# Output rows finished block by block, first turns between them, and the feed-forward's token sums made in one piece in SBUF

## The chip, the cores and the metric

The kernel runs on one core of a Trainium2 chip. The metric is device time in microseconds (us) of one launch; the time before is the median of three runs.

## The reference

Two transformer blocks in sequence on 1024 tokens of 1024 features in float32. The parts that the change touches are the output product of each block's mixer, its residual and norm, and the feed-forward behind it:

```
x = x + rms_norm(merged @ w_o, norm_mix_post)                      # stage D
h = rms_norm(x, norm_ffn_pre)
f = (silu(h @ w_ffn_gate) * (h @ w_ffn_up)) @ w_ffn_down           # stage E
...
h = h + mix @ w_out                                                # stage G
h = h + conv_ffn(rmsnorm(h, norm_ffn_g), w_up, conv_w, conv_b, w_down)   # stage H
return rmsnorm(h, norm_final_g)
```

## The kernel before

The kernel is written per engine: each stage A to H has a function for each engine's queue (`pe_D`, `act_D`, `dve_D`, `sp_D`, `pool_D` and so on), the order in a function is the order on the engine, and semaphores tie the queues together. Every float32 operand is split into a high part (rounded, made by ScalarE with a copy) and a low part (the remainder, made by VectorE with a subtraction), and a product is three matmuls: high with high, low with high, high with low.

Stages D and G (`pe_rows`, `act_rows`, `dve_rows`) multiply 1024 token rows by a 1024x1024 weight. Tokens are eight blocks of 128; the first half (blocks 0 to 3) and the second half (4 to 7) each take the eight 128-row pieces of the weight in turn, and with each piece the four blocks of the half, six matmuls of 512 columns a block, in PSUM banks 0 to 7. ScalarE splits the pieces (`split_H`, L332), VectorE makes their low parts (`split_L`, L337). A finished block of y is copied out by ScalarE (`act_copy`, L1765); in D alone y is normed (`act_stats`, L1795 and L1798, then VectorE's L1821 and L1823); VectorE adds the residual (`dve_x`, L1833), ScalarE takes its squares (`act_x`, L1807 and L1810), and VectorE norms it to h (`dve_h`, L1841). Blocks 0 to 3 are through this while the second half's rows run.

Then each block of h is turned so that features lie on partitions, which the feed-forward needs: TensorE transposes eight tiles (`to_feature_pe`, L438), ScalarE copies them out as the high part hH (`act_turn`, L450) and VectorE makes the low part hL (`dve_turn`, L455). The order around this is written by hand. On TensorE `pe_turn` turns blocks 0 to 3 behind the last row, and then puts the first 24 matmuls on tokens 0 to 511 (`first_tiles`, L1913) in pieces of 12 between the turns of 4 to 7, with small filler matmuls (`keep_busy`, L362) ahead of a turn. On ScalarE and VectorE `tail` does the turns 0 to 3, then for each of blocks 4 to 7 its residual and norm and the turn of the block before.

Stages E and H (`pe_ffn`, `act_ffn`, `dve_ffn`, `pool_ffn`, `sp_ffn`) compute 22 tiles of 128 hidden columns for gate and up. Tile 0 is done the plain way (`first_tiles` for tokens 0 to 511 and 512 to 1023). Tiles 1 to 21 are done with seven quarter products in place of eight ("quarters" 0 to 6, twelve matmuls each, L2541), which need sums of weight blocks (made by GpSimd in E, L2175 to L2180; loaded from DRAM in H) and four sums of token quarters S1 to S4. With x1 and x2 the two feature halves of tokens 512 to 1023, and the same of tokens 0 to 511 kept in S3 and S4, `dve_turn` makes the token sums block by block for blocks 4 to 7: four subtractions of 512 columns (L463, L465, L467, L468), of which two read x1 or x2 from PSUM. ScalarE makes the high parts of the sums (`sums_H`, L2256), VectorE the low parts (`sums_low`, L2384); the weights' quarters have the same pair (`high`, L2269, and `low`, L2388). VectorE subtracts the finished quarter products (`tile_sum`, L2435). In H a convolution over tokens stands between (`taps`, L2374 and L2378). The load of a tile's weights waits until quarter 6's low part of the tile before is made. The load of tile 1's weights waits for `ffn_memory_free`: all eight turned blocks split and the residual stored.

Of the kernel before, what the change touches and what calls it, by code (L numbers as in the profile page):

```python
# [27 lines left out]
ALU = mybir.AluOpType  # L28
# [40 lines left out]
def build(nc, a, out):  # L69

    ctx = ExitStack()
    with ctx:
# [145 lines left out]
        SHARED["token_sums"] = {"D": 16, "G": 16}  # L218
# [205 lines left out]
        def turn_bank(tag, c):  # L424

            return 2 * (c % 2) + (0 if tag == "E" and c < 4 else 4)

        def to_feature_pe(e, tag, hn, b):
# [3 lines left out]
            if b >= 6 and tag in "DG":  # L432
                e.wait_ge(sem("token_sums"), since(tag, "token_sums", 4 * (b - 5) - 1))
# [10 lines left out]
        def act_turn(e, tag, b):  # L444
            e.wait_ge(sem("block_transposed"), since(tag, "block_transposed", b + 1))
            if tag in "DG":
                e.activation((S3 if b < 4 else S1)[:, :, b % 4 * P:(b % 4 + 1) * P], turned(tag, b)[:, 0:4, :], ACT.Copy)
                if b < 4:
                    e.activation(S4[:, :, b * P:(b + 1) * P], turned(tag, b)[:, 4:8, :], ACT.Copy)
            e.activation(hH[:, :, b * P:(b + 1) * P], turned(tag, b), ACT.Copy).then_inc(sem("block_H"), 1)  # L450

        def dve_turn(e, tag, b):
# [1395 lines left out]
        def tail(block, turn):  # L1848

            for b in range(4):  # L1850
                turn(b)
            block(4)
            for b in range(5, NB):
                block(b)
                turn(b - 1)
            turn(NB - 1)

        def act_rows(e, tag, U0, bufs, y_norm):
            def block(b):
                act_block(e, tag, b, b // 4 * 4, b // 4 * 4 + 4, bufs, None, y_norm)  # L1860

            for n in range(2 * KT):
                if n or tag != "D":
                    split_H(e, U0 + n + 1)
                if n == KT:
                    for b in range(4):
                        act_copy(e, tag, b, bufs, U0)
                if KT < n <= KT + 4:
                    block(n - KT - 1)
            for b in range(4, NB):  # L1870
                act_copy(e, tag, b, bufs, U0)
            split_H(e, U0 + 2 * KT + 1)
# [1578 lines left out]
```

## Time and profile before

| | us |
|---|---|
| median of 3 runs (lowest, highest) | 3072.98 (3068.73, 3077.15) |
| the profiled execution | 3069.26 |
| its span in the trace | 3067.5 |
| PE busy | 2912.4 (95%) |
| DVE busy | 1898.6 (62%) |
| ACT busy | 1316.8 (43%) |
| POOL busy | 702.7 (23%) |

PE is TensorE, DVE VectorE, ACT ScalarE, POOL GpSimd and SP the queue that issues most loads. Busy shares are means over stages with different limits. The chain is the work that ended last, followed back from the last instruction; on a timeline each row is one instruction or a run of like ones, with its start from the beginning of the span, its duration, and in brackets the idle time of the engine before it and what ended it. Instructions of one engine overlap a little, so start to start is shorter than the duration.

### The profile page before, as it was taken

How to read it: one execution, taken by the hardware profiler on the slowest of the kernel's cores; microseconds unless marked ns; L12 is line 12 of the kernel's file. 1: busy time of each engine (PE TensorE's matmuls, PEld its weight loads, DVE VectorE, ACT ScalarE, POOL GpSimd, SP SyncE). 2: the span in 40 equal slices, each digit the busy share in tenths (PEclk: the TensorE clock that was granted, in tenths of full speed). 3: DMA queues.
4: the chain of work that ended last, by engine and by line, in shares of the span. 5: the costliest groups of instructions: out<-in, count | busy, mean ns of one | idle time of the engine just before them, and what ended most of it. 6: DMA issues, size and time to landing. Idle time of an engine off the chain costs nothing.

```text
span 3067.5 us, 41157 instructions
## 1 busy us (share of the span) xinstructions
PE 2912.4 (95%) x14905; PEld 2383.7 (78%) x14905; DVE 1898.6 (62%) x2692; ACT 1316.8 (43%) x2136; POOL 702.7 (23%) x659
## 2 busy tenths in 40 slices
PE   8999999999989998999999999999989899999998
PEld 6777787787777777788778887778867777777887
DVE  3546566566576647666766575455663766778656
ACT  3541351451452445333224554465654544444544
POOL 3211131131141001333664001234430000033300
PEclk9999999999999999999999999999989899999999
DMA  4246355345443552555457764657765333476865
GB/s 137 78 147 130 128 142 158 105 150 129 125 126 80 214 206 97 141 157 156 162 187 267 256 201 148 152 175 176 192 202 154 114 119 120 126 232 214 301 220 195
DMA packets 333205, 499.85 MB, mean 163 GB/s; under 512 B 19170, under 2 KB 214512, under 8 KB 333056
## 3 DMA queue, kind: packets, MB, share of 16 engines
q1 hardware_dynamic: 276064, 298.16, 30.4%
q0 software_dynamic: 51184, 182.90, 21.5%
q10 hardware_dynamic: 5808, 16.79, 1.9%
q8 instruction: 95, 1.56, 0.2%
q14 instruction: 54, 0.44, 0.0%
HBM read 390.77 MB, written 199.29 MB: 192 GB/s over the span
## 4 chain that ended last, share of the span: by engine, by line
PE 66%; DVE 17%; ACT 6%; DMA 5%; issue 4%; POOL 1%; DVEq 0%; SPq 0%; ACTq 0%
PE PS L674 20%; PE PS L2541 13%; PE PS L2561 13%; PE PS L380 5%; PE PS L1507 2%; DVE gate_up L2435 2%; DMA w_raw<-in_w_ffn_up 2%; DVE w_L L2388 1%; PE PS L1401 1%; PE PS L1473 1%; PE PS L1390 1%; PE PS L3231 1%; PE PS L3218 1%; DVE hidden L2415 1%; DVE silu_out L2415 1%
## 5 line engine op out<-in xcount | busy, mean ns | idle before, releaser
L674 PE MATMUL PS<-hH,w_H 128*128 128x512 f32 x1072 | 452.3, 422 | 27.1 <-DVE w_L L337 14.3
L674 PE MATMUL PS<-hH,w_L 128*128 128x512 f32 x1072 | 425.5, 397 | 0.0
L674 PE MATMUL PS<-hL,w_H 128*128 128x512 f32 x1072 | 423.2, 395 | 0.0
L337 DVE TENSOR_TENSOR w_L<-w_raw,w_H 128x1024 fp32r<-128x1024 f32 x107 | 131.4, 1231 | 215.6 <-ACT w_H L332 215.5
L674 PEld LDWEIGHTS PS<-hH,w_H 128*128 128x128 f32 x1072 | 206.4, 193 | 72.5 <-issue 13.7
L674 PEld LDWEIGHTS PS<-hH,w_L 128*128 128x128 f32 x1072 | 204.0, 190 | 46.0
L674 PEld LDWEIGHTS PS<-hL,w_H 128*128 128x128 f32 x1072 | 205.7, 192 | 35.5 <-issue 1.7
L2541 PE MATMUL PS<-hH,fast_w 128*128 128x512 f32 x672 | 226.3, 397 | 2.4 <-DVE fast_w L2388 2.4
L2541 PE MATMUL PS<-sums,w_H 128*128 128x512 f32 x672 | 213.7, 400 | 9.4 <-DVE gate_up L2435 9.3
L2541 PEld LDWEIGHTS PS<-sums,w_H 128*128 128x128 f32 x672 | 125.7, 190 | 46.4 <-DVE gate_up L2435 14.2
L332 ACT ACTIVATE w_H<-w_raw 128x1024 fp32r<-128x1024 f32 x107 | 113.2, 1058 | 111.6 <-PE PS L380 110.1
L688 ACT ACTIVATE unit_staged<-PS 128x512 f32<-128x512 f32 x100 | 59.8, 601 | 235.0 <-PE PS L674 209.3
L2838 POOL TENSOR_SCALAR prob<-prob,den_inverse 128x128 f32<-128x128 f32 (+3 forms) x64 | 110.3, 1723 | 219.6 <-DVE den_inverse L3048 219.2
L2388 DVE TENSOR_TENSOR fast_w<-w_raw,fast_w 128x512 fp32r<-128x512 f32 x84 | 121.3, 1444 | 54.7 <-ACT fast_w L2269 54.7
L2541 PEld LDWEIGHTS PS<-hH,fast_w 128*128 128x128 f32 x672 | 126.3, 188 | 36.9 <-ACT gate_up L2314 3.9
L2541 PE MATMUL PS<-hH,w_H 128*128 128x512 f32 x336 | 133.8, 398 | 7.9 <-DVE gate_up L2435 7.8
L814 POOL TENSOR_TENSOR stick_kept<-stick_kept,stick_left 128x128 f32<-128x128 f32 (+7 forms) x64 | 77.2, 1206 | 275.7 <-DVE stick_left L1116 275.7
L2541 PE MATMUL PS<-sums,w_L 128*128 128x512 f32 x336 | 133.4, 397 | 0.0
L2541 PE MATMUL PS<-hL,fast_w 128*128 128x512 f32 x336 | 132.8, 395 | 0.0
L2541 PE MATMUL PS<-hL,w_H 128*128 128x512 f32 x336 | 132.1, 393 | 0.0
L2541 PE MATMUL PS<-hH,w_L 128*128 128x512 f32 x336 | 131.9, 392 | 0.0
L2541 PE MATMUL PS<-sums,fast_w 128*128 128x512 f32 x504 | 122.8, 392 | 0.0
(477 smaller groups left out, 6693.2 us busy)
## 6 DMA issues: line engine op xcount, KB each, us to landing
up_sums<-in_w_up POOLq DMA_DIRECT2D x24, 1408.0 KB, 10.3
w_raw<-in_w_in SPq DMA_DIRECT2D x62, 512.0 KB, 4.4
u_scratch<-unit_staged SPq DMA_DIRECT2D x50, 512.5 KB, 4.7
hidden_scratch<-hidden SPq DMA_DIRECT2D x44, 512.0 KB, 4.0
pair_sum<-hidden_scratch POOLq DMA_DIRECT2D x44, 512.0 KB, 4.9
pair_sums<-pair_sum POOLq DMA_DIRECT2D x22, 1024.0 KB, 5.5
turned_raw<-pair_sums SPq DMA_DIRECT2D x88, 256.0 KB, 3.3
turned_raw<-down_sums SPq DMA_DIRECT2D x88, 256.0 KB, 4.2
```

The costliest lines, as they stand in the source:

```text
L332: e.activation(wH[c % 2][:, :, :], raw[c % 2][:, :, :], ACT.Copy).then_inc(s_wH, 1)
L337: e.tensor_tensor(wL[c % 2][:, :, :], raw[c % 2][:, :, :], f32(wH[c % 2][:, :, :]), ALU.subtract).then_inc(s_wL, 1)
L380: mm = e.matmul(PS[:, bank + half, :], x[:, k, tok * P:(tok + 1) * P], w[:, half * HALF:(half + 1) * HALF], start=(first and j == 0), stop ...
L674: mm = e.matmul(PS[:, f.bank(o, half), :], w[:, k0 + k, :], x[:, k, half * HALF:(half + 1) * HALF], start=(k == 0 and j == 0), stop=(k == ...
L814: e.tensor_tensor(beta[s % 3][:, S - w:S], beta[s % 3][:, S - w:S], left[s % 2][:, S - w + 1:S + 1], ALU.mult).then_inc(sem("weights_writt ...
L1507: mm = e.matmul(PS[:, 2 + q, blk(j)], lhsT[:, 4 * q + j, :], rhs[:, 4 * q + j, :], start=True, stop=True)
L2388: e.tensor_tensor(b_slot(q, U0, 1), b_source(q, U0), f32(b_slot(q, U0, 0)), ALU.subtract)\
L2415: e.scalar_tensor_tensor(out=y[:, 1:S], in0=x[:, 0:S - 1], scalar=cvt[:, o + 1:o + 2], in1=y[:, 1:S], op0=ALU.mult, op1=ALU.add).then_inc( ...
L2435: e.tensor_tensor(out, x, y, ALU.add if op == "add" else ALU.subtract).then_inc(sem("fast_sum"), 1)
L2541: mm = e.matmul(PS[:, Q_BANK[q], :], w[:, k, :], x[:, k, :], start=(q in Q_FIRST and k == 0 and j == 0), stop=(k == 3 and j == 2), skip_gr ...
L2561: mm = e.matmul(PS[:, DOWN_BANK[q] + b, :], x[:, b * P:(b + 1) * P], w, start=(q in DOWN_FIRST and i == 0 and j == 0), stop=(i == NG - 1 a ...
L2838: e.tensor_scalar(prob[G % 3][:, 0:w], prob[G % 3][:, 0:w], inv_den[:, G % NA:G % NA + 1], None, ALU.mult)\
```

## The change

It does five things, in both D and G (and the stages E and H behind them):

1. `pe_rows`: the last two of the sixteen weight pieces are taken block by block (both pieces for block 4, then for 5, 6, 7) in place of piece by piece. Behind block 5 and behind block 6 stands the turn of block 0 and of block 1, each waiting for the copy of block 4 or 5 out of PSUM. Turns 0 to 3 use PSUM banks 0 to 3 in every stage.
2. `act_rows` and `dve_rows`: a new order written out by hand for the copies, norms, residuals and turns of the tail.
3. The token sums leave `dve_turn`. `act_turn` copies both feature halves of blocks 4 to 7 out (S1 and S2), and `dve_token_sums` makes the four sums with four subtractions of 2048 columns in SBUF, behind the last block and behind the low part of quarter 0.
4. `act_ffn` and `dve_ffn`: quarter 0's weights and tile 0's silu come ahead of the high parts of the sums.
5. `sp_ffn`: tile 1's weights are loaded as soon as tile 0's are split; only H's weight sums still wait for `ffn_memory_free`.

The diff, cut:

```
         def act_turn(e, tag, b):
             e.wait_ge(sem("block_transposed"), since(tag, "block_transposed", b + 1))
             if tag in "DG":
                 e.activation((S3 if b < 4 else S1)[:, :, b % 4 * P:(b % 4 + 1) * P], turned(tag, b)[:, 0:4, :], ACT.Copy)
-                if b < 4:
-                    e.activation(S4[:, :, b * P:(b + 1) * P], turned(tag, b)[:, 4:8, :], ACT.Copy)
+                e.activation((S4 if b < 4 else S2)[:, :, b % 4 * P:(b % 4 + 1) * P], turned(tag, b)[:, 4:8, :], ACT.Copy)
...
         def dve_turn(e, tag, b):
...
-            s1, s2, s3, s4 = (t[:, :, blk] for t in (S1, S2, S3, S4))
-            x1, x2 = turned(tag, b)[:, 0:4, :], turned(tag, b)[:, 4:8, :]
-            e.tensor_tensor(s1, s1, x2, ALU.subtract).then_inc(s, 1)
...
-            e.tensor_tensor(s2, s3, s1, ALU.subtract).then_inc(s, 1)
...
-            e.tensor_tensor(s3, x1, s3, ALU.subtract).then_inc(s, 1)
-            e.tensor_tensor(s4, s4, s2, ALU.subtract).then_inc(s, 1)
+        def dve_token_sums(e, tag):
+
+            done = sem("token_sums")
+            e.tensor_tensor(S3, S1, S3, ALU.subtract).then_inc(done, 1)
+            e.tensor_tensor(S1, S1, S2, ALU.subtract).then_inc(done, 1)
+            e.wait_ge(done, since(tag, "token_sums", 2))
+            e.tensor_tensor(S2, S2, S3, ALU.subtract).then_inc(done, 1)
+            e.wait_ge(done, since(tag, "token_sums", 3))
+            e.tensor_tensor(S4, S4, S2, ALU.subtract).then_inc(done, 1)
...
+            for n in range(2 * KT - 2):
                 for b in range(4):
...
+                    rows(n, b)
+            for b in range(4):
+                for n in (2 * KT - 2, 2 * KT - 1):
+                    rows(n, b)
+                between(b)
...
         def act_rows(e, tag, U0, bufs, y_norm):
...
+            copy(4)
+            stats(4)
+            copy(5)
+            stats(5)
+            turn(0)
+            copy(6)
+            x(4)
+            turn(1)
+            copy(7)
+            stats(6)
+            split(2 * KT)
+            split(2 * KT + 1)
+            x(5)
+            turn(2)
+            turn(3)
+            stats(7)
+            x(6)
+            turn(4)
+            x(7)
+            for b in range(5, NB):
+                turn(b)
...
         def pe_turn(e, tag, bufs, U1):
-            e.wait_ge(sem("y_copied"), since(tag, "y_copied", NB))
...
-            for b in range(4):
-                turn(b)
+            turn(2)
+            turn(3)
+            e.wait_ge(sem("y_copied"), since(tag, "y_copied", NB))
+            keep_busy(e, 6, 12)
             work(0)
...
+        def turned_behind_rows(e, tag, bufs):
+            def between(b):
+                if b in (1, 2):
+                    e.wait_ge(sem("y_copied"), since(tag, "y_copied", 4 + b))
+                    to_feature_pe(e, tag, bufs[3][:, b - 1, :], b - 1)
...
+            e.dma_start(rg[:, :, :], tile(w_first, c_first, 1)).then_inc(sem("fast_loaded"), 16)
             if summed:
+                e.dma_start(ru[:, 4:8, :], tile(w_second, c_second, 1)[:, 4:8, :]).then_inc(sem("stream_loaded1"), 16)
                 e.wait_ge(sem("weights_summed"), 16 * (DOWN_E_PARTS + UP2_PARTS))
-            ffn_memory_free(e, prev)
-            weights(1)
+                ffn_memory_free(e, prev)
+                for i in range(2):
+                    sums_loaded(i, 1)
+            else:
+                e.dma_start(ru[:, :, :], tile(w_second, c_second, 1)).then_inc(sem("fast_loaded"), 16)
...
-            sums_low(1, S2L, S2H, S2)
-            sums_low(2, S3L, S3H, S3)
+            low(0, 0, None)
+            dve_token_sums(e, prev)
             if conv:
                 taps(0, 0)
-            for q in range(5):
+            sums_low(1, S2L, S2H, S2)
+            low(1, 0, None)
+            sums_low(2, S3L, S3H, S3)
+            for q in range(2, 5):
                 low(q, 0, None)
```

How the instructions then stand, at the places of which the prediction speaks. ScalarE at the end of D, before, from block 4's copy on (L1765 copies y out, L332 splits weights, L447 to L450 are a turn, L1795 and L1798 the squares of y):

```order
L1765 ACTIVATE h_normalised<-PS 128x1024 [waits y_done] x3
L1765 ACTIVATE h_normalised<-PS 128x1024 [waits w_unit_used]
L332 ACTIVATE w_H<-w_raw 128x1024 [waits w_unit_used,w_raw_loaded1]
L447 ACTIVATE ffn_sum<-PS 128x4x128 [waits block_transposed]
L449 ACTIVATE x_res_e<-PS 128x4x128
L450 ACTIVATE hH<-PS 128x8x128
L447 ACTIVATE ffn_sum<-PS 128x4x128 [waits block_transposed]
L449 ACTIVATE x_res_e<-PS 128x4x128
```
The turns of blocks 0 to 3 stood in a row behind the copies, ahead of any squares.

ScalarE there now (line numbers are the changed file's; L1764 copies, L1794 and L1797 take the squares of y, L445 to L447 are a turn, L1806 the squares of x):

```order
L1764 ACTIVATE h_normalised<-PS 128x1024 [waits y_done]
L1794 ACTIVATE junk_d,sum_squares<-h_normalised 128x1024 [waits squares,squares2,y_copied]
L1797 ACTIVATE std<-sum_squares,eps 128x1 [waits squares]
L1764 ACTIVATE h_normalised<-PS 128x1024 [waits y_done]
L1794 ACTIVATE junk_d,sum_squares<-h_normalised 128x1024 [waits squares,squares2,y_copied]
L1797 ACTIVATE std<-sum_squares,eps 128x1 [waits squares]
L445 ACTIVATE ffn_sum<-PS 128x4x128 [waits block_transposed]
L446 ACTIVATE x_res_e<-PS 128x4x128
L447 ACTIVATE hH<-PS 128x8x128
L1764 ACTIVATE h_normalised<-PS 128x1024 [waits y_done]
L1806 ACTIVATE junk_d,sum_squares<-x_new 128x1024 [waits squares,squares2,x_new]
L1809 ACTIVATE std<-sum_squares,eps 128x1 [waits squares2]
```
Squares now stand between the copies, and the first turn behind two of them.

VectorE where E begins, before, from block 7's low part on (L455 is the low part of a turn, L463 to L468 block 7's token sums, L2384 low parts of the sums, L2388 low parts of weights):

```order
L455 TENSOR_TENSOR hL<-PS,hH 128x8x128 [waits block_H]
L463 TENSOR_TENSOR x_res_e<-x_res_e,PS 128x4x128
L465 TENSOR_TENSOR ffn_sum<-ffn_sum,x_res_e 128x4x128 [waits token_sums]
L467 TENSOR_TENSOR ffn_sum<-PS,ffn_sum 128x4x128 [waits token_sums]
L468 TENSOR_TENSOR x_res_e<-x_res_e,ffn_sum 128x4x128
L2384 TENSOR_TENSOR sums<-ffn_sum,sums 128x2048 [waits x_stored1,sums_H,x_stored0,block_L]
L2384 TENSOR_TENSOR sums<-ffn_sum,sums 128x2048 [waits sums_H]
L2388 TENSOR_TENSOR fast_w<-w_raw,fast_w 128x512 [waits fast_H]
```
One block's sums stood behind its own low part, and the low parts of the sums came next.

VectorE there now (L452 a turn's low part, L2449 low parts of weights, L457 to L462 the token sums, L2445 low parts of the sums):

```order
L452 TENSOR_TENSOR hL<-PS,hH 128x8x128 [waits block_H] x3
L2449 TENSOR_TENSOR fast_w<-w_raw,fast_w 128x512 [waits x_stored1,fast_H,x_stored0,block_L]
L457 TENSOR_TENSOR ffn_sum<-x_res_e,ffn_sum 128x2048
L458 TENSOR_TENSOR x_res_e<-x_res_e,ffn_sum 128x2048
L460 TENSOR_TENSOR ffn_sum<-ffn_sum 128x2048 [waits token_sums]
L462 TENSOR_TENSOR x_res_e<-x_res_e,ffn_sum 128x2048 [waits token_sums]
L2445 TENSOR_TENSOR sums<-ffn_sum,sums 128x2048 [waits sums_H]
L2449 TENSOR_TENSOR fast_w<-down_raw,fast_w 128x512 [waits fast_H]
```
The sums of one block became those of all four, and quarter 0's low part now stands ahead of them.

## Rows read from the trace of the kernel before

**Rows 1.** The page, part 4: shares of the whole chain by engine.
```profile
PE 66%; DVE 17%; ACT 6%; DMA 5%; issue 4%; POOL 1%; DVEq 0%; SPq 0%; ACTq 0%
```

**Rows 2.** Chain, D to E: start us, us, what.
```profile
1142.91 28.28 PE PS L380 x120
...
1211.65 1.14 DVE hL L455
```

**Rows 3.** Timeline of ACT, D's last turns: start, us, engine, line, operation, shape, idle before.
```profile
1171.21 1.02 ACT L1765 ACTIVATE h_normalised<-PS 128x1024 f32<-128x1024 f32 x1 [0.37 <-PE PS L380]
1172.13 1.05 ACT L332 ACTIVATE w_H<-w_raw 128x1024 fp32r<-128x1024 f32 x1
1173.42 0.60 ACT L447 ACTIVATE ffn_sum<-PS 128x512 f32<-128x512 f32 x1 [0.24 <-PE PS L438]
...
1175.30 0.62 ACT L447 ACTIVATE ffn_sum<-PS 128x512 f32<-128x512 f32 x1
...
1182.51 1.07 ACT L1795 ACTIVATE junk_d<-h_normalised 128x1024 f32<-128x1024 f32 x1
...
1183.90 1.04 ACT L1795 ACTIVATE junk_d<-h_normalised 128x1024 f32<-128x1024 f32 x1
```

**Rows 4.** Timeline of DVE, D to E.
```profile
1161.17 1.23 DVE L337 TENSOR_TENSOR w_L<-w_raw,w_H 128x1024 fp32r<-128x1024 f32 x1 [4.38 <-ACT w_H L332]
...
1214.75 0.68 DVE L468 TENSOR_TENSOR x_res_e<-x_res_e,ffn_sum 128x512 f32<-128x512 f32 x1
1217.59 5.59 DVE L2384 TENSOR_TENSOR sums<-ffn_sum,sums 128x2048 fp32r<-128x2048 f32 x2 [2.16 <-ACT sums L2256]
1223.11 1.77 DVE L2388 TENSOR_TENSOR fast_w<-w_raw,fast_w 128x512 fp32r<-128x512 f32 x1
...
1233.34 0.68 DVE L2388 TENSOR_TENSOR w_L<-w_raw,w_H 128x512 fp32r<-128x512 f32 x1
```

**Rows 5.** Timeline of PE, D to E.
```profile
1183.95 0.50 PE L1913 MATMUL PS<-hH,w_H 128*128 128x512 f32 x1 [1.56 <-DVE hL L455]
...
1189.58 1.70 PE L362 MATMUL PS<-ident 128*128 128x128 f32 x14
...
1191.90 0.47 PE L1913 MATMUL PS<-hH,w_H 128*128 128x512 f32 x1
...
1248.42 0.77 PE L2541 MATMUL PS<-hH,w_H 128*128 128x512 f32 x1 [5.17 <-DVE gate_up L2435]
```

**Rows 6.** Windows: span, us, busy us (count) of PE, PEld, DVE, ACT, POOL, PE clock, DMA, GB/s.
```profile
1189.60:1200.00 10.40, 10.40 (x71) 9.31 (x70) 10.19 (x13) 7.08 (x14) 1.60 (x3) 1.00 0.60 202
...
1248.40:1253.40 5.00, 4.98 (x12) 3.98 (x13) 2.37 (x4) 1.15 (x2) 0.00 (x0) 0.53 0.00 0
...
2410.50:2424.70 14.20, 12.62 (x49) 10.03 (x49) 10.40 (x12) 8.58 (x8) 0.00 (x0) 0.89 0.49 131
2424.70:2436.00 11.30, 8.83 (x36) 6.61 (x36) 10.40 (x13) 7.52 (x9) 0.00 (x0) 1.00 0.05 20
```

**Rows 7.** Timeline of POOL, first two tiles of E.
```profile
1218.88 2.16 POOL L2175 TENSOR_TENSOR down_raw<-w_raw 128x512 f32<-128x512 f32 x1 [16.74 <-DMA w_raw<-in_w_ffn_up]
...
1241.23 1.30 POOL L2175 TENSOR_TENSOR down_raw<-w_raw 128x512 f32<-128x512 f32 x1
...
1245.41 1.71 POOL L2180 TENSOR_TENSOR down_raw<-w_raw,down_raw 128x512 f32<-128x512 f32 x1
```

**Rows 8.** Chain, G to H.
```profile
2325.96 43.82 PE PS L380 x192
...
2382.53 7.51 PE PS L1913 x24
...
2409.38 1.14 DVE hL L455
...
2415.29 4.50 DVE sums L2384 x2
...
2436.05 21.14 PE PS L2541 x84
```

More of the change, by code:

```diff
@@ L1846, in act_block, with stats, x @@
                       lambda i: act_x(e, tag, i, bufs, min(i + 2, end) if y_norm else 0))
[L1848 to L1862 removed]
+        def act_rows(e, tag, U0, bufs, y_norm):
+            copy = lambda b: act_copy(e, tag, b, bufs, U0)
+            turn = lambda b: act_turn(e, tag, b)
+            split = lambda n: split_H(e, U0 + n)
+            def stats(b):
+                if y_norm:
+                    act_stats(e, tag, b, bufs, None, b // 4 * 4)
+            def x(b):
+                act_x(e, tag, b, bufs, min(b + 2, b // 4 * 4 + 4) if y_norm else 0)
+            for n in range(2 * KT - 1):
@@ L1863, in act_rows @@
                 if n or tag != "D":
-                    split_H(e, U0 + n + 1)
+                    split(n + 1)
                 if n == KT:
                     for b in range(4):
-                        act_copy(e, tag, b, bufs, U0)
+                        copy(b)
+                if n == KT + 1:
+                    stats(0)
                 if KT < n <= KT + 4:
[L1869 to L1872, printed above, removed]
@@ new lines, in act_rows @@
+            stats(5)
[16 more added lines that the diff above has]
+                turn(b)
+        def dve_rows(e, tag, U0, bufs, y_norm):
+            x = lambda b: dve_x(e, tag, b, bufs, None, y_norm)
+            h = lambda b: dve_h(e, tag, b, bufs)
+            turn = lambda b: dve_turn(e, tag, b)
+            split = lambda n: split_L(e, U0 + n)
+            for n in range(2 * KT - 1):
@@ L1881, in dve_rows @@
                 if n or tag != "D":
-                    split_L(e, U0 + n + 1)
+                    split(n + 1)
+                if n == KT + 1:
+                    x(0)
                 if KT < n <= KT + 4:
-                    block(n - KT - 1)
-            split_L(e, U0 + 2 * KT + 1)
-            tail(block, lambda b: dve_turn(e, tag, b))
+                    if n < KT + 4:
+                        x(n - KT)
+                    h(n - KT - 1)
+            x(4)
+            x(5)
+            turn(0)
@@ L1888, in pe_turn @@
+            h(4)
+            turn(1)
+            x(6)
+            split(2 * KT)
+            split(2 * KT + 1)
+            h(5)
+            turn(2)
+            turn(3)
+            x(7)
+            h(6)
+            turn(4)
+            h(7)
+            for b in range(5, NB):
+                turn(b)
         def pe_turn(e, tag, bufs, U1):
-            e.wait_ge(sem("y_copied"), since(tag, "y_copied", NB))
             turn = lambda b: to_feature_pe(e, tag, bufs[3][:, b, :], b)
             work = lambda i: first_tiles(e, tag, U1, 0, i // 2, 4 * (i % 2))
-            for b in range(4):
-                turn(b)
+            turn(2)
@@ L1906, in first_tiles @@
             if k0 == 0:
-                if u == 0:
+                if u == 0 and half:
                     keep_busy(e, 2 * u + half, 12)
```

81 lines of the change are left out of this document (40 added, 41 removed).

## The prediction

> **What bounds the kernel now.** I read first the page's chain of work that ended last [rows 1]: TensorE carries 66% of it, VectorE 17%, ScalarE 6%, so the question for each edit is whether TensorE gets its next work sooner. The change touches the two places where a pass over output rows (stage D, stage G) hands over to a feed-forward (E, H), so I next read the chain there [rows 2]: the last rows end at 1171.2 (1142.91 + 28.28), and the last turned block is split at 1212.8 (1211.65 + 1.14); TensorE's last long wait ends at 1248.42, and from there it has no gap [rows 5, 6]. I call the instant at which block 7 is split T. Then the timelines: ScalarE [rows 3], VectorE [rows 4], TensorE [rows 5] and GpSimd [rows 7], the windows [rows 6] for busy time and granted clock, and the chain of the second hand-over [rows 8], where T is 2410.5 and TensorE runs on from 2436.05. The reader is to see three spans at each place: rows' end to the first tiles (1183.95 and 2382.53), first tiles to T, and T to the start of the unbroken run.
>
> **Span 1, to the first tiles.** They wait for the split of block 3. What changes: turns 0 and 1 go between the rows, and ScalarE gets the copies of blocks 4 to 7 and half of their squares ahead of turns 2 and 3. TensorE first. A group of six matmuls is 6 x 0.2333 (28.28 / 120 [rows 2]) = 1.4 us. The last two weights are 48 matmuls, 11.2 us, so they begin at 1160.0. Done block by block, the second of them is wanted after 1.4 us, but its low half is ready only at 1162.4 (1161.17 + 1.23 [rows 4]); before, it was wanted at 1165.6. That is a new wait of 1.0 us. Block 5 then ends at 1162.4 + 3 x 1.4 = 1166.6, and ScalarE has from there, in its written order up to turn 3: three copies (1.02 each, 0.92 from start to start), squares of blocks 5 and 6 and x-squares of 4 and 5 (four at 1.39, from 1182.51 to 1183.90), two weight splits (1.05) and four turns (1.88, from 1173.42 to 1175.30) [rows 3]: 2.8 + 5.6 + 2.0 + 7.5 = 17.9 us with nothing to wait for. It is done at 1184.5; VectorE's split and the signals add 1.4: first tiles at 1185.9, **2.0 us later** than now. VectorE's x and h steps of these blocks run beside it and hide behind ScalarE; the two turns between the rows cost TensorE 1.7 us there and save it 1.7 behind them. In G the squares of y do not exist, which takes 2.8 us off ScalarE; rows end at 2369.8 (2325.96 + 43.82 [rows 8]), and the same sum gives 2382.5, **as now**.
>
> **Span 2, first tiles to T.** Now 28.85 us in D (to 1212.8) and 28.0 in G, and on the chain stands VectorE, with the token sums of blocks 4 to 6 among its work: 2.65 us a block (from 1212.8 to 1214.75 + 0.68 for block 7, the same four instructions [rows 4]), 8 us per place. The change takes them out, and x and h of blocks 4 to 7 are finished by then. What is late next is TensorE itself: 48 matmuls (11.2), four times filler and turn (1189.58 to 1191.90, 2.32 [rows 5]) = 9.3, then ScalarE's turn 1.88, VectorE's split 1.23 and signals 0.4: 24.0 us. So of the 8 us taken from VectorE's queue at most 4.9 are won. ScalarE's turns there grow by one copy of 0.5 us; it has idle time, and only the last one (in the 1.88) counts. One thing is to be added. TensorE will have idled some 8 us ahead of the first tiles (turn 3's transposes end near 1178). In D it idled 1.56 us directly ahead of them and ran the 24 in 5.63 us; in G the 24 took 7.51 [rows 5, 8], which is 2.0 more. After an idle time of 5.17 us the granted clock was 0.53 of full speed for the next 5 us, the 1.2 GHz level for most of it [rows 5, 6]. I take 2.0 us at both places; the bounds are 0 (as in D now) and 5.6 (24 matmuls at half speed). So 26.0: T comes **0.85 us earlier** in D (+2.0 - 2.85) and **2.0 earlier** in G.
>
> **Span 3, T to the unbroken run.** TensorE has 48 matmuls of half 1 there, so the four sums on 2048 columns, now behind block 7 on VectorE, look covered; but what ends last is VectorE's own queue. In E the unbroken run starts 14.4 us after the low part of quarter 6 (1233.34 + 0.68 to 1248.42), because that low part frees the weights' buffers and the next tile's load, GpSimd's sums, the high parts and VectorE's low parts follow; nothing in this tail is edited. From T to the start of that low part are now 20.5 us. Removed: block 7's own sums (2.65) and the wait for ScalarE's two high copies of sums (1215.43 to 1217.59, 2.15), which the new order hides. Added: 0.75, because quarter 0's high part must come first (half as wide as the split of 1.05 us; an estimate with its signals), and four sums at 2.25 (two in 4.50 [rows 8]) = 9.0. That is +4.95 without any contention. GpSimd makes the weight sums of tile 1 beside it: undisturbed, four operations take 5.9 us (1241.23 to 1245.41 + 1.71); now the first took 2.16 in place of 1.30, and VectorE's first low part 1.77 in place of 0.68 [rows 4, 7]. The pair of 2048-column splits took 5.59 against 4.50 in H, where GpSimd does nothing, and three low parts (the first is the row at 1223.11) some 1.0 more each: VectorE lost 4.1 us. With the load moved ahead of the turns GpSimd starts at T and not at 1218.88, so its 5.9 us meet the token sums. The loss lies between 0 and 5.9; I take 5.1, as each of the four operations but the very first half second stands against a VectorE instruction that is ready. 5.1 - 4.1 = 1.0, so **+5.95 us** in E.
>
> The Trainium skill says in SBUF — State Buffer, section "Who interferes with whom", that a `tensor_tensor` with both inputs in SBUF and a GpSimd operation that reads SBUF exclude each other for a whole instruction. The pairs of lengthened rows just named agree with it. It speaks against this change, since two of a block's four old sums read an operand from PSUM and the new ones read only SBUF; by it the loss would be all 5.9 us, and the span +6.75 instead of +5.95.
>
> In H GpSimd has no sums to make. TensorE's unbroken run starts 25.5 us after T, when VectorE has done quarter 6 and the first tile sum. In these 25.5 us VectorE was busy 10.40 + 10.40 = 20.8 us [rows 6], and the rest it waited. Without block 7's sums 18.15, with the four new ones 27.15, with 0.95 ahead of them (quarter 0's high part and a small copy of columns) 28.1; the waits are gone, since ScalarE works ahead of VectorE now. **+2.6 us**.
>
> The early weight loads cost nothing: SP's queue holds only waits there. They bring GpSimd's early start and no more, since quarter 1's low part now stands behind the token sums on VectorE. The turn banks for stage A change no wait, and its rows have the same instructions: 0.
>
> **Sum.** E: -0.85 + 5.95 = +5.1. H: -2.0 + 2.6 = +0.6. Together **+5.7 us** on the profiled execution's 3069.26, so 3075.0. The median of the three runs, 3072.98, is 3.7 us higher; against that I predict **3078.7 us**. This is 0.19%, and a measurement of this kernel tells about 0.3% (9.2 us) from no change, so my forecast is "no change that can be told, on the slow side". Bounds of the unknown costs: contention -5.1 to +0.8, clock -4.0 to +7.2.
>
> **Rivals.**
> (a) The clock holds. If the first tiles run at full speed at both places, as D's do now, 4.0 us fall away: +1.7, or 3074.7. For it speaks D's 5.63 us, against it that the idle time grows fivefold and G's 7.51.
> (b) Slower, by the clock alone. The place is the half-0 tiles, cut into pieces of 12 by fillers and turns. If TensorE stays at the 1.2 GHz level through all 48 matmuls and not only the first ones, each further matmul costs 0.233 us; 24 more at two places are 11.2 us: +16.9, or 3089.9. It decides from 15 further slow matmuls on (3.5 us), where the sum passes 9.2. Against it stands the window from 1189.6 to 1200.0, the same mixture, at granted clock 1.00 [rows 6].
> The Trainium skill, TensorE: Matmul & The Clock Gate, section "Part 4: PE-mode transpose", says that transposes do not count as activity for the clock; by that, the fillers could not hold it, and (b) would be likelier. The window just named does not show that, though it does not exclude it after a longer idle time.
> (c) Faster: ScalarE is not the bound of span 1. If turns 2 and 3 are taken as soon as TensorE has them (1178), the first tiles come 5 us earlier at each place and without the idle time: -10 - 4 + 5.7 = -8.3, or 3064.7. Against it are the 17.9 us of written order, which leave no gap.
> (d) The change does not do what it says: excluded by the order of instructions; the sums do stand behind the last block.
>
> **How the numbers follow.** Forecast 0.60, (a) 0.20, (b) 0.13, (c) 0.07. The forecast lies 3.5 us below the 9.2 us bound; with the repeat runs 8 us apart I count 0.08 of its 0.60 beyond it. Slower: 0.13 + 0.08 = 0.21. Faster: half of (c), 0.04. Same: 0.75. The range takes (a) less some noise at its lower end and half of (b) at its upper: 3069 to 3086; outside are (c) and about half of (b).
>
> **What the changed profile would show.** Right: a wait of about 1 us on `w_L` inside the last rows; ScalarE without a gap from block 5's copy to turn 3; first tiles near 1186 and 2382.5 with a low granted clock; TensorE without gaps from there to turn 7; four 128x2048 subtractions behind the last split, stretched in E and 2.28 us in H; TensorE waiting ahead of quarters 1 and 3. Wrong: turns 2 and 3 taken early, or the unbroken run starting less than 39 us (E) or 27 us (H) after T.

## The result, and the profile after

| | before | after |
|---|---|---|
| median of 16 runs each, us (lowest, highest) | 3072.07 (3065.28, 3077.15) | 3078.46 (3071.13, 3087.57) |
| the profiled execution, us | 3069.26 | 3080.89 |
| its span, us | 3067.5 | 3079.2 |

The ratio of the runs is 1.0023, with a 95% interval of 1.0014 to 1.0032: 7 us slower, 4 to 10, which is 0.23% and within the 0.3% taken as no change. The two profiled executions lie 11.6 us apart, more than the runs do. The page's chain of after has nearly the same make-up as [rows 1]:

```profile
PE 66%; DVE 16%; ACT 6%; DMA 5%; issue 4%; POOL 1%; DVEq 0%; SPq 0%; ACTq 0%
```

The chain from D to E, and from G to H, where after answers to [rows 2, 8]:

```profile
1148.67 17.08 PE PS L380 x72
...
1168.20 4.48 PE PS L380 x18
...
1192.34 7.12 PE PS L1960 x24
...
1216.63 1.24 DVE hL L452
...
1257.81 5.47 PE PS L2605 x12
...
1280.55 9.51 PE PS L2605 x40
```

```profile
2336.37 32.94 PE PS L380 x144
...
2393.36 7.34 PE PS L1960 x24
...
2417.88 1.24 DVE hL L452
...
2447.07 10.09 PE PS L2605 x36
```

The last two weights of D begin at 1148.67 + 17.08 = 1165.75, against 1160.0 before. So 5.75 us of the 11.6 arise ahead of the first line that the change moves. They are no effect of it: the kernel x2 below has before's program up to there, and TensorE's row that stands at 1142.91 in before stands 6.4 us later in it:

```profile
1149.28 0.73 PE L380 MATMUL PS<-w_H,merged_H 128*128 128x512 f32 x2 [0.62 <-DVE w_L L337]
```

Eight others share after's program up to the row at 1168.20, and in them and after that row starts anywhere between 1164.85 and 1172.12. The trace is therefore read place by place. I measure on TensorE's timeline: from the end of the wait on `w_L` to the first tiles, from there to T (here the first matmul of half 1), and from T to the unbroken run. The rows on TensorE that set these marks, and their idle times, answer to [rows 5]:

```profile
1168.20 0.73 PE L380 MATMUL PS<-w_H,merged_H 128*128 128x512 f32 x2 [1.07 <-DVE w_L L337]
...
1192.34 0.79 PE L1960 MATMUL PS<-hH,w_H 128*128 128x512 f32 x1 [7.32 <-DVE hL L452]
...
1217.91 0.50 PE L1960 MATMUL PS<-hH,w_H 128*128 128x512 f32 x1 [2.04 <-DVE hL L452]
```

```profile
1257.81 0.77 PE L2605 MATMUL PS<-hH,w_H 128*128 128x512 f32 x1 [5.12 <-DVE gate_up L2499]
```

TensorE waits 1.07 us on `w_L`, idles 7.32 us ahead of the first tiles and 5.12 us ahead of the run. In D ScalarE, answering to [rows 3], has no bracket from block 5's copy to the end of turn 3, 17.9 us (first and last row):

```profile
1172.71 1.03 ACT L1764 ACTIVATE h_normalised<-PS 128x1024 f32<-128x1024 f32 x1 [0.27 <-PE PS L380]
...
1189.56 1.05 ACT L447 ACTIVATE hH<-PS 128x1024 fp32r<-128x1024 f32 x1
```

In G it has one, ahead of block 6's copy:

```profile
2379.83 1.03 ACT L1764 ACTIVATE h_normalised_g<-PS 128x1024 f32<-128x1024 f32 x1 [0.71 <-PE PS L380]
```

VectorE behind T, and GpSimd beside it, answering to [rows 4, 7]:

```profile
1218.65 1.13 DVE L2449 TENSOR_TENSOR fast_w<-w_raw,fast_w 128x512 fp32r<-128x512 f32 x1 [0.80 <-ACT fast_w L2324]
1219.71 3.36 DVE L457 TENSOR_TENSOR ffn_sum<-x_res_e,ffn_sum 128x2048 f32<-128x2048 f32 x1
1223.00 3.38 DVE L458 TENSOR_TENSOR x_res_e<-x_res_e,ffn_sum 128x2048 f32<-128x2048 f32 x1
1226.41 3.26 DVE L460 TENSOR_TENSOR ffn_sum<-ffn_sum 128x2048 f32<-128x2048 f32 x1
1229.71 2.29 DVE L462 TENSOR_TENSOR x_res_e<-x_res_e,ffn_sum 128x2048 f32<-128x2048 f32 x1
...
1242.66 0.68 DVE L2449 TENSOR_TENSOR w_L<-w_raw,w_H 128x512 fp32r<-128x512 f32 x1
```

```profile
1217.94 1.29 POOL L2230 TENSOR_TENSOR down_raw<-w_raw 128x512 f32<-128x512 f32 x1 [22.18 <-DVE hL L452]
1219.32 1.61 POOL L2232 TENSOR_TENSOR down_raw<-w_raw,down_raw 128x512 f32<-128x512 f32 x1
1220.88 3.34 POOL L2233 TENSOR_TENSOR down_raw<-w_raw 128x512 f32<-128x512 f32 x1
1224.19 3.33 POOL L2235 TENSOR_TENSOR down_raw<-w_raw,down_raw 128x512 f32<-128x512 f32 x1
```

Three of the token sums take 3.26 to 3.38 us and the last, with GpSimd done, 2.29; GpSimd's sums take 1.61 to 3.34 us beside them, against 1.28 to 1.30 where they come first or alone (x6). The rows take turns: from 1219.32 on, each ends a nearly fixed time behind the end of the other engine's, GpSimd's at 1220.93, 1224.22 and 1227.52, which is 1.14 to 1.15 us behind VectorE's, and VectorE's sums at 1223.07, 1226.38 and 1229.67, 2.14 to 2.16 us behind GpSimd's. So here one waits until the other's whole instruction is through. In H, where GpSimd does nothing, the sums take 2.29 us each (first row here, the other three read the same):

```profile
2420.48 2.29 DVE L457 TENSOR_TENSOR ffn_sum<-x_res_e,ffn_sum 128x2048 f32<-128x2048 f32 x1
```

All kernels in one table, in us from the profiled executions (a dash where no wait on `w_L` marks the start). The places come from one execution of each kernel, the ratio from all its runs, so the two need not agree to the microsecond; where they differ by more than a few, the text says so.

| kernel | D: to first tiles | to T | E: to the run | G: to first tiles | to T | H: to the run | ratio to before, 95% interval |
|---|---|---|---|---|---|---|---|
| before | – | 28.89 | 35.58 | – | 28.04 | 25.48 | 1 |
| after | 24.14 | 25.57 | 39.90 | 21.59 | 25.80 | 27.91 | 1.0023, 1.0014 to 1.0032 |
| x1 sums by block | 24.13 | 27.87 | 34.44 | 21.59 | 26.81 | 26.72 | 1.0003, 0.9995 to 1.0012 |
| x2 sums only | – | 24.22 | 39.84 | – | 25.97 | 27.90 | 1.0001, 0.9985 to 1.0016 |
| x3 GpSimd held | 24.14 | 25.51 | 41.06 | 21.59 | 25.89 | 27.91 | 1.0011, 0.9996 to 1.0026 |
| x4 fillers | 24.13 | 24.21 | 39.80 | 21.58 | 24.20 | 27.91 | 1.0000, 0.9990 to 1.0009 |
| x5 turns first | 18.05 | 25.81 | 39.90 | 17.91 | 25.79 | 27.91 | 0.9981, 0.9970 to 0.9993 |
| x6 GpSimd early | 24.12 | 27.05 | 36.39 | 21.56 | 25.82 | 27.90 | 1.0001, 0.9988 to 1.0014 |
| x7 combined | 18.05 | 25.83 | 35.97 | 17.91 | 25.80 | 27.25 | 0.9975, 0.9963 to 0.9987 |
| x8 few fillers | 18.05 | 25.68 | 37.61 | 17.92 | 22.14 | 27.25 | 0.9947, 0.9929 to 0.9964 |
| x9 best | 18.06 | 24.75 | 37.54 | 17.93 | 20.58 | 27.24 | 0.9952, 0.9935 to 0.9969 |

### The profile page after: what moved, and what is told of

The parts are those of the page before. It is cut to its first block, busy times and chain, and to the rows that moved or that the text cites. A ratio compares the mean times of both kernels' runs of the same rounds, so it can differ in the third digit from the quotient of the medians.

```text
span 3079.2 us, 41140 instructions
## 1 busy us (share of the span) xinstructions
PE 2920.1 (95%) x14905; PEld 2387.1 (78%) x14905; DVE 1896.7 (62%) x2668; ACT 1319.6 (43%) x2144; POOL 703.6 (23%) x659
## 4 chain that ended last, share of the span: by engine, by line
PE 66%; DVE 16%; ACT 6%; DMA 5%; issue 4%; POOL 1%; DVEq 0%; SPq 0%; ACTq 0%
PE PS L668 20%; PE PS L2605 12%; PE PS L2625 12%; PE PS L380 5%; PE PS L1501 2%; DVE gate_up L2499 2%; DMA w_raw<-in_w_ffn_up 2%; DVE w_L L2449 2%; PE PS L1467 1%; PE PS L1395 1%; PE PS L1384 1%; PE PS L3295 1%; PE PS L3282 1%; DVE hidden L2479 1%; DVE silu_out L2479 1%
## 5 line engine op out<-in xcount | busy, mean ns | idle before, releaser
L332 ACT ACTIVATE w_H<-w_raw 128x1024 fp32r<-128x1024 f32 x107 | 113.0, 1058 | 104.8 <-PE PS L380 78.3
L2449 DVE TENSOR_TENSOR fast_w<-w_raw,fast_w 128x512 fp32r<-128x512 f32 x84 | 119.6, 1423 | 53.6 <-ACT fast_w L2324 53.6
```

Source lines behind the costliest of these rows:

```text
L332: e.activation(wH[c % 2][:, :, :], raw[c % 2][:, :, :], ACT.Copy).then_inc(s_wH, 1)
L2449: e.tensor_tensor(b_slot(q, U0, 1), b_source(q, U0), f32(b_slot(q, U0, 0)), ALU.subtract)\
```

## The experiments

All edits are to the changed kernel, except x2. x7 has the edits of x5 and x6, x8 builds on x7 and x9 on x8; of these only what is new is shown. All code is cut, and cuts inside it are marked by dots.

**x1, the sums back, block by block.** The new row order, the early loads and the new order of the first tile stay; ScalarE's copy of S2 and the old waits go back with the sums.

```
 def dve_turn(e, tag, b):
     ...
+    e.tensor_tensor(s1, s1, x2, ALU.subtract)
+    ...
 def dve_ffn(...):
     low(0, 0, None)
-    dve_token_sums(e, prev)
```

> The changed kernel, but the token sums go back to VectorE block by block, behind each turned block, as in the kernel before. Theory (the price sits behind T, on VectorE's queue): first tiles to T stays at 25.5 to 26 us, since TensorE sets it and VectorE had 7.6 + 2.3 + 3.9 us of idle time there for 3 x 2.65 us of sums; T to the unbroken run falls from 39.9 to about 36 us in E and from 28.0 to about 26 us in H. Some 6 us less than the changed kernel, ratio to the kernel before 1.000 (0.999 to 1.001). Rival (the sums are the bound of span 2 wherever x and h stand): first tiles to T goes back to 28 to 29 us at both places, the gain behind T is given back, ratio about 1.002.

Measured: ratio 1.0003. T to the run fell by 5.5 us in E and 1.2 in H. T itself came 2.3 and 1.0 us later, and the idle time ahead of it reads 2.86 in place of 2.04 us:

```profile
1221.36 0.50 PE L1966 MATMUL PS<-hH,w_H 128*128 128x512 f32 x1 [2.86 <-DVE hL L455]
...
1255.80 0.77 PE L2609 MATMUL PS<-hH,w_H 128*128 128x512 f32 x1 [5.12 <-DVE gate_up L2503]
```

So VectorE's sums cost about 0.8 us ahead of T; the rest of D's 2.3 goes with the granted clock, which was 0.50 and 0.75 in the first and second 4 us of the tiles, where after has 0.63 and 1.00 (0.50 is the 1.2 GHz level, 1.00 the 2.4 GHz level). D's 27.87 us lie near the rival's 28, but more by the clock than by the sums. The theory holds in kind: the sums are cheaper ahead of T than behind it. Its size is less sure: the places are 3.3 us below the changed kernel, 4.7 without the slower clock in D, and the ratio 6.

**x2, the sums alone.** The kernel before with its own row order, with the change's S2 copy on ScalarE, its sums, its early loads and its order of the first tile. The core of it:

```
-            e.tensor_tensor(s1, s1, x2, ALU.subtract).then_inc(s, 1)
-            ...
+            low(0, 0, None)
+            dve_token_sums(e, prev)
```

> The kernel before with its own order of output rows, and only the token sums moved behind the last block, with the order of the feed-forward's first tile and the early loads that go with them. Theory: the first tiles stay where they are before (no 1.0 us wait on w_L, D's 24 matmuls in 5.6 us); first tiles to T falls from 28.9 to between 24 and 26 us in D and from 28.0 to 26 in G; T to the unbroken run is as in the changed kernel, 39.9 us in E and 28.0 in H. Sum -3 to -5, +4.3, -2, +2.4: between -0.3 and +1.7 us, ratio 1.000. Rival (x and h of blocks 4 to 7, still on VectorE there, hold T at 28 us by themselves): +6 us, ratio 1.002.

Measured: ratio 1.0001, and from the table -4.7, +4.3, -2.1 and +2.4 us, in all -0.1. Ahead of them the first tiles stand where they did in G and 0.9 us earlier in D (40.16 us behind the row at 1149.28; 41.04 in before). The theory holds. With x1 this shows how the change comes to its time. The new row order alone (x1) and the sums alone (x2) cost nothing that can be told; together they cost 7 us. In D the sums alone bring T 4.7 us nearer to the first tiles and the row order alone 1.0 nearer, but both together only 3.3: VectorE can be relieved only down to TensorE's own 24 us and a slow start, and the price behind T is paid in full.

**x3, GpSimd held back.**

```
     tile_loaded(1)
+    e.wait_ge(sem("token_sums"), since(prev, "token_sums", 4))
     weight_sums(0, None)
```

> The changed kernel, but GpSimd waits for the four token sums before its first weight sums in E. Theory A (only the token sums suffer): they take 2.28 us each, 9.1 in place of 12.3, and the unbroken run in E starts 36.5 us behind T in place of 39.9; ratio to the changed kernel -0.0011. Theory B, which I hold (a GpSimd sum costs VectorE its own time wherever the two meet): the token sums take 2.28 us, but the low parts behind them are stretched by about the same 3 us, and the unbroken run stands at 39 to 40.5 us; ratio to the kernel before unchanged at 1.002.

Measured: the token sums took 2.28 to 2.29 us each, and the run started 41.06 us behind T, 1.2 later than in the changed kernel. Theory A's number is far off, B's 39 to 40.5 just short, and neither had the reason. The first rows are VectorE's, the last is GpSimd's:

```profile
1223.12 2.28 DVE L457 TENSOR_TENSOR ffn_sum<-x_res_e,ffn_sum 128x2048 f32<-128x2048 f32 x1
...
1237.69 1.09 DVE L2450 TENSOR_TENSOR fast_w<-down_raw,fast_w 128x512 fp32r<-128x512 f32 x1 [3.22 <-ACT fast_w L2325]
1239.49 2.58 DVE L2446 TENSOR_TENSOR sums<-ffn_sum,sums 128x2048 fp32r<-128x2048 f32 x1 [0.72 <-ACT sums L2312]
```

```profile
1232.44 3.18 POOL L2230 TENSOR_TENSOR down_raw<-w_raw 128x512 f32<-128x512 f32 x1 [32.76 <-DVE x_res_e L462]
```

VectorE now waits 3.22 us for quarter 1's high part, which ScalarE makes from GpSimd's second sum. GpSimd's first took 3.18 us, because here VectorE came first: GpSimd's started beside a low part that VectorE had begun at 1232.18 and that kept its 2.28 us. The meeting at the token sums was traded for a wait. The ratio, 1.0011 with an interval of 0.9996 to 1.0026, tells the two theories neither from each other nor from this.

**x4, more fillers ahead of the first tiles.**

```
-    keep_busy(e, 6, 12)
+    keep_busy(e, 6, 60)
```

> The changed kernel with 60 in place of 12 filler transposes ahead of the first tiles (5.3 us more of them at 0.11 us each, into an idle time of 7.3 us in D and 5.5 in G). Theory (the idle time is what lowers the clock, any work on TensorE holds it): the first 24 matmuls go from 7.1 and 7.3 us to 5.6 at both places, T comes 1.5 and 1.7 us earlier, ratio 1.0013. Rival (transposes do not count as activity for the clock): the first 24 stay above 7 us, and fillers at half speed (0.21 us each) end some 3 to 5 us behind the split and delay the first tiles by that; ratio 1.003 to 1.005.

The fillers' row, the idle time behind it, and a window of 5.6 us from the first tiles, in x4 and then in after (the granted clock is the third figure from the end):

```profile
1183.98 6.71 PE L362 MATMUL PS<-ident 128*128 128x128 f32 x60
1192.78 0.50 PE L1960 MATMUL PS<-hH,w_H 128*128 128x512 f32 x1 [2.08 <-DVE hL L452]
```

```profile
1192.78:1198.40 5.62, 5.62 (x25) 4.60 (x26) 3.88 (x5) 0.98 (x3) 0.54 (x1) 1.00 0.51 162
2389.14:2394.75 5.61, 5.61 (x25) 4.59 (x26) 2.43 (x3) 0.05 (x1) 0.54 (x1) 1.00 0.24 97
```

```profile
1192.34:1197.94 5.60, 5.60 (x19) 4.51 (x20) 3.88 (x5) 0.97 (x3) 0.54 (x1) 0.74 0.49 156
2393.36:2398.96 5.60, 5.60 (x18) 4.49 (x19) 2.43 (x3) 0.05 (x1) 0.54 (x1) 0.70 0.23 94
```

The granted clock was 1.00 at both places in place of 0.74 and 0.70, and T came 1.4 and 1.6 us earlier. The theory holds and the rival falls: these fillers, transposes of an identity that the trace lists as matmuls, held the clock (in x9, 36 of them did so too). The ratio fell to 1.0000, more than the 3.0 us that the two places show; the rest isn't explained by them.

**x5, turns 2 and 3 first on ScalarE.** VectorE's order follows.

```
     copy(4); stats(4); copy(5)
-    stats(5)
     turn(0); copy(6)
-    x(4)
     turn(1)
+    split(2 * KT)
     copy(7)
-    stats(6); split(2 * KT); split(2 * KT + 1); x(5)
     turn(2); turn(3)
+    stats(5); x(4); stats(6); x(5); split(2 * KT + 1)
     stats(7); x(6); turn(4)
+    turn(5)
     x(7)
     ...
```

> The changed kernel with another order on ScalarE and VectorE alone: turns 0 to 3 ahead of the squares of blocks 4 to 7 (except the first), only the first of the two weight splits ahead of them, and x and h of blocks 5 to 7 behind turn 3. Theory (ScalarE's written order is the bound of span 1): four squares of 1.45 us and a split of 1.0 leave ScalarE's way to turn 3, so the first tiles come some 5.9 us earlier in D (18.2 us behind the end of the wait on w_L in place of 24.1) and 3.6 in G; TensorE's idle time ahead of them falls from 7.3 and 5.5 us to 1 to 2 and the first 24 matmuls take 5.6 us; first tiles to T is 24.2 us at both places, TensorE's own work; T to the unbroken run as in the changed kernel (39.9 and 27.9). Sum -12.7 us, ratio to the kernel before 0.998. Rival (x and h of blocks 5 to 7, now late on VectorE, hold T): first tiles to T goes up to 28 us or more and takes back 4 us or more per place, ratio 1.000 to 1.001.

Measured: the first tiles 6.1 and 3.7 us earlier, ratio 0.9981. ScalarE's order was the bound of span 1. But first tiles to T stayed at 25.8, not 24.2:

```profile
1189.35 0.50 PE L1962 MATMUL PS<-hH,w_H 128*128 128x512 f32 x1 [3.17 <-DVE hL L452]
...
1198.89 0.47 PE L1962 MATMUL PS<-hH,w_H 128*128 128x512 f32 x1 [1.39 <-DVE w_L L337]
```

In D TensorE waits 1.39 us for the second weight split, which I had moved too far back; in G the first 4 us ran at a granted clock of 0.57 though the idle time ahead was 3.23 us and no longer 5.54; in D, after 3.17 us, it was 1.00. A shorter idle time alone did not hold the clock there; x7, the same program up to D's first tiles, had 0.66 behind the same 3.17 us. The ratio meets the theory's 0.998 by luck: the places are 9.5 us below the changed kernel, where the theory had 12.7 and the ratio says 13.

**x6, GpSimd's sums early.**

```
     def pool_ffn(e, tag, prev, U0, parts):
-        ffn_memory_free(e, prev)
+        if tag == "H":
+            ffn_memory_free(e, prev)
         ...
         tile_loaded(1)
+        e.wait_ge(sem("block_transposed"), since(prev, "block_transposed", 5))
         weight_sums(0, None)
+        ffn_memory_free(e, prev)
```

> The changed kernel, but GpSimd makes its first four weight sums in E as soon as block 4's transposes are done and the weights are loaded, some 15 us ahead of T, in place of at T. Theory (the loss at the token sums is GpSimd's meeting with VectorE, and VectorE has idle time ahead of T): the token sums take 2.28 us each, nobody waits for GpSimd, and the unbroken run in E starts 36.4 us behind T in place of 39.9; ratio to the kernel before 1.0012. Rival (the meeting is only moved to VectorE's h and x steps ahead of T, or the next tile's load ends last anyway): T comes up to 3 us later or the run starts 39 to 40 us behind T, ratio unchanged at 1.002.

```profile
1204.23 1.28 POOL L2231 TENSOR_TENSOR down_raw<-w_raw 128x512 f32<-128x512 f32 x1 [7.72 <-PE PS L436]
1205.60 1.30 POOL L2233 TENSOR_TENSOR down_raw<-w_raw,down_raw 128x512 f32<-128x512 f32 x1
1206.85 1.28 POOL L2234 TENSOR_TENSOR down_raw<-w_raw 128x512 f32<-128x512 f32 x1
1208.08 2.29 POOL L2236 TENSOR_TENSOR down_raw<-w_raw,down_raw 128x512 f32<-128x512 f32 x1
```

```profile
1221.49 2.29 DVE L457 TENSOR_TENSOR ffn_sum<-x_res_e,ffn_sum 128x2048 f32<-128x2048 f32 x1
```

Measured: the run starts 36.39 us behind T, as expected to a tenth: 3.5 us is what GpSimd cost there. GpSimd's first three sums, with no token sum beside them, take 1.28 to 1.30 us each. T came 1.5 us later in D by the clock alone (0.50 and 0.74 in the first two 4 us). The ratio is 1.0001; its interval, 0.9988 to 1.0014, holds the expected 1.0012.

**x7, both, and quarter 0 without the wait for block 7's split** (on ScalarE; VectorE's `low` likewise).

```
-    ffn_memory_free(e, prev)
     ...
     high(0, 0, None)
+    ffn_memory_free(e, prev)
```

> Both edits together (turns first, GpSimd's sums early), and quarter 0's high and low part without the wait for block 7's split. Theory: the parts add up: -12.7 us, -3.5 us and -0.8 us at each of two places against the changed kernel, ratio to the kernel before 0.9965. Rival (with TensorE's bound the only one left in span 2, VectorE now holds x, h and GpSimd's meeting there): half of it, ratio 0.999.

Measured: 0.9975. The places give -9.8 us in D and E and -4.3 in G and H against after, 14.1 in place of 17.8. The 3.2 us by which x5 had been overrated at T are missing here too; the parts do add up, to within 0.5 us.

**x8, few fillers between the turns.**

```
-    keep_busy(e, turn_bank(tag, b), 14)
+    keep_busy(e, turn_bank(tag, b), 4)
```

> The combined kernel with 4 in place of 14 filler transposes ahead of each of turns 4 to 7. Theory (TensorE's own work is the bound of span 2): 4 x 10 x 0.11 = 4.4 us less work at each place, of which VectorE and ScalarE let through 1 to 4, ratio to the kernel before 0.994 to 0.996. Rival (the fillers hold the clock): TensorE idles, its clock falls, the 12 matmuls between the turns take 4 to 5 us in place of 2.8, and nothing is won or 2 to 6 us per place are lost, ratio 0.997 to 1.000.

Measured: 0.9947, within the theory's 0.994 to 0.996. In G T came 3.7 us earlier. In D it hardly moved, with a wait of 2.49 us for the weight split and 1.51 for block 7's h, and the run in E started 1.6 us later behind T than in x7. There the rival has its part: behind the wait the granted clock was 0.63 and 12 matmuls took 4.2 us in place of 2.8, and behind T it was 0.57, where x7 had 1.00:

```profile
1196.63 0.76 PE L1962 MATMUL PS<-hH,w_H 128*128 128x512 f32 x1 [2.49 <-DVE w_L L337]
```

```profile
1212.78:1216.78 4.00, 4.00 (x11) 3.13 (x12) 4.00 (x3) 0.00 (x0) 0.00 (x0) 0.57 0.00 0
```

In all the places are 2.2 us better than x7's and the ratio 8.6, so that the ratio's meeting the theory is partly luck: the two intervals touch, and the rest isn't explained by the places.

**x9, fillers ahead of the first tiles and the split earlier.** Shown is VectorE's order; on ScalarE the split goes ahead of `x(5)`.

```
-    keep_busy(e, 6, 12)
+    keep_busy(e, 6, 36)
...
-    x(6); h(5); split(2 * KT + 1)
+    split(2 * KT + 1); x(6); h(5)
```

> The combined kernel with few fillers, and two more edits: 36 in place of 12 filler transposes ahead of the first tiles (2.6 us more of them into an idle time of 3.2 us), and the second weight split ahead of x of block 6 and h of block 5 (TensorE waited 1.4 to 2.5 us for it in D in two of the runs). Theory: the first 24 matmuls run at full clock at both places (1.5 us each), and D's wait for the split goes; first tiles to T falls to about 22 us in D and 20.6 in G; 3 to 5 us less than the kernel with few fillers, ratio to the kernel before 0.993 to 0.994. Rival (h of block 7 on VectorE is what T waits for, as its 1.5 and 0.5 us of wait ahead of turn 7 say): T moves with VectorE, not with TensorE, and at most 1 us per place is won, ratio 0.9945.

Measured: G's 20.58 us from the first tiles to T are the theory's 20.6; D's 24.75 are the rival's, with T behind VectorE's h. The first row is TensorE's, the next three are VectorE's, then GpSimd's and a window on TensorE's clock:

```profile
1207.99 1.09 PE L436 MATMUL PS<-ident,h_normalised 128*128 128x128 f32 x8 [1.77 <-DVE h_normalised L1840]
```

```profile
1205.61 2.33 DVE L1840 SCALAR_TENSOR_TENSOR h_normalised<-x_new,rstd,gain_h_rows 128x1024 f32<-128x1024 f32 x1
1207.86 1.21 DVE L452 TENSOR_TENSOR hL<-PS,hH 128x1024 fp32r<-128x1024 f32 x1
...
1224.05 2.29 DVE L2449 TENSOR_TENSOR sums<-ffn_sum,sums 128x2048 fp32r<-128x2048 f32 x1 [2.01 <-ACT sums L2315]
```

```profile
1206.81 2.26 POOL L2236 TENSOR_TENSOR down_raw<-w_raw 128x512 f32<-128x512 f32 x1
```

```profile
1212.00:1216.00 4.00, 3.57 (x10) 2.79 (x11) 4.00 (x4) 0.00 (x0) 0.00 (x0) 0.64 0.00 0
```

The h of block 7 takes 2.33 us in place of 1.28 beside GpSimd's early sum (the split behind it, which reads PSUM, its usual 1.21), and TensorE waits for it. Behind T the clock is 0.64, so the first half-1 tile, ScalarE's Silu behind it and its copy of the sums come later, and VectorE waits 2.01 us; x8 waited 2.00 there and x7 0.41. The ratio, 0.9952, is short of the theory's 0.993 to 0.994, fits the rival's 0.9945 and can't be told from x8's. Both beat the two kernels of this study, by some 15 us against before.

## Why the prediction was right

The prediction was +5.7 us, "no change that can be told, on the slow side"; the runs say +7.0, 4.3 to 9.8. By its spans:

- **Span 1.** D: from the last two weights' start to the first tiles 26.6 us (1192.34 - 1165.75) against 24.0, so +2.6 where I had +2.0. The wait on `w_L` (1.07 for 1.0) and ScalarE's gapless 17.9 us are as written; the rest is 0.3 us more for VectorE's split, which now comes as a pair, and 0.3 for block 5's copy. (28.28 / 120 is 0.236 and not 0.2333; the rows start 0.2333 apart, so nothing hangs on it.) G: 24.05 (2393.36 - 2336.37 - 32.94) against 23.7 (48 of the 192 matmuls of [rows 8] are 10.95 us), +0.3 for 0. There the sum was not done as written: D's first tiles come 14.7 us behind the old end of the rows (1185.9 - 1171.2), so its terms give 2369.8 + 14.7 - 2.8 = 2381.7, which is 0.8 us earlier and not "as now". ScalarE was not without a wait in G either: the 0.71 us ahead of block 6's copy make up most of the 1.1 us between the two. That ScalarE was the bound was argued from its order; x5 shows it.
- **Span 2.** D 25.57 us, G 25.80, for 26.0: TensorE is the bound, by the fillers and turns and a slow start. The slow start cost 1.5 and 1.7 us (the 24 in 7.12 and 7.34 against 5.63) where I took 2.0. x4 shows it by taking it away. T moved by +2.6 - 3.3 = -0.7 in D (-0.85 predicted) and +0.3 - 2.2 = -1.9 in G (-2.0).
- **Span 3, the mis-sized term.** +4.3 in E for +5.95, +2.4 in H for +2.6. All of E's lies ahead of quarter 6's low part (1242.66, 24.8 us behind block 7's split at 1217.87; 20.5 before), and the tail behind it is as long as before. "I take 5.1" for the meeting with GpSimd was too much: VectorE lost 0.45 + 1.07 + 1.09 + 0.97 = 3.6 us at quarter 0's low part and three sums (each against 0.68 or 2.29); x6 shows 3.5. Two things were wrong in it. The 5.9 us that I called undisturbed come from rows of before with VectorE's low parts beside them, stretched as well:

```profile
1241.03 2.06 DVE L2388 TENSOR_TENSOR fast_w<-w_raw,fast_w 128x512 fp32r<-128x512 f32 x1 [4.21 <-ACT fast_w L2269]
...
1245.92 1.75 DVE L2388 TENSOR_TENSOR fast_w<-w_raw,fast_w 128x512 fp32r<-128x512 f32 x1
```

In x6 one sum takes 1.28 to 1.30 us, so four take some 5.2. And I had counted each GpSimd sum in full, where VectorE loses only what is left of the one that is running when its own instruction comes: 0.5 us at the first and 1.0 to 1.1 at the others. The early load let GpSimd start at T (1217.94), as predicted.
- **Not in the sum:** 0.8 us in E behind the run's first quarter (22.7 us from 1257.81 to 1280.55; before, the next such stretch took 21.9), of which 0.4 is a new wait on VectorE.

In all +4.4 at D and E and +0.5 at G and H, 4.9 us; the runs' +7.0 has it within its interval, and the 2 us between are not placed. That +5.7 comes so near is partly luck: the mechanisms are the predicted ones, but at D and E span 3 was 1.65 us too long and span 2 0.45, and against that stand 0.6 us too few in span 1 and the 0.8 us left out.

The Trainium skill's rule (SBUF — State Buffer, "Who interferes with whom") is borne out: sums with both inputs in SBUF and GpSimd's sums wait for each other, a whole instruction at a time by the ends listed with the rows, while in x9 a split that reads PSUM beside a GpSimd sum stays at 1.21 us. The 5.9 us that the prediction drew from the rule don't follow from it: VectorE's loss is the rest of a running GpSimd sum each time, 3.6 us in all.

The rivals: (a), the clock holds, did not happen, and (b), 1.2 GHz through all 48, neither: in D the granted clock was 0.63 in the first 4 us of the tiles and 1.00 in the next, in G 0.57 and 1.00. The Trainium skill's sentence on transposes (TensorE: Matmul & The Clock Gate, "Part 4: PE-mode transpose") is not borne out by x4's fillers; the trace doesn't tell whether they run in the mode that the page means. (c), ScalarE not the bound, is refuted by x5.

## What to carry over

When two edits relieve the same engine ahead of the same event, their gains don't add: the next bound (here TensorE's own work and clock) takes the second one back, while each edit's price behind the event is paid in full. Put work where an engine waits: in VectorE's idle time ahead of T the token sums cost 0.8 us (x1); with them behind T the changed kernel is 5.5 us (E) and 1.2 us (H) longer there than x1. And where an operation is lengthened by another engine, ask for whom that engine hurries: GpSimd's sums could be made 16 us earlier, where VectorE had time for it (with a tighter order, in x9, no longer all of it), but not later, because a quarter waits for them. When two engines exclude each other, a meeting costs the later one what is left of the earlier one's instruction, and a price for it has to be read from rows that stood alone.

## What was unexpected of the hardware

The filler transposes held the granted clock at 1.00 through 2.08 us of idle time when 60 of them (6.71 us) stood ahead, while with 12 of them and 3.2 us of idle time it was 0.57 in G (x5). The idle time directly ahead does not decide it: in before, G's first tiles had 0.52 behind 0.79 us. What is the same program up to there was granted different clocks from run to run: the first 4 us of D's tiles had 0.63 in after, 0.64 in x3, 0.50 in x1 and x6, and stretches upstream differ too. From 700 to 720 us the clock was 0.76 in after and 1.00 before, and VectorE's rows, 0.3 us late ahead of it, are 3.2 late behind it (737.50 for 734.29): part of the 5.75 us ahead of the change.

VectorE and GpSimd took whole turns at the token sums, and who came first kept its time: in x3 VectorE's low part stayed at 2.28 us and GpSimd's sum took 3.18 in place of 1.28.
